# A decoder block with gathered experts: last values product moved behind two branch products, queries and residual re-ordered

### What is the reference?

```python
q, k_cmp, ... , gate_nsa, gate_mla = split(rms_norm(h, g1) @ w_in)
y_nsa = nsa_attention(...) @ w_branch_nsa         # compressed, selected and window attention
y_mla = mla_attention(...) @ w_branch_mla
merged = sigmoid(gate_nsa) * y_nsa + sigmoid(gate_mla) * y_mla
h = h + merged @ w_out
x = rms_norm(h, g2)
q = (x @ w_query).reshape(T, 8, 2, 128)           # one query of 256 columns for each of 8 heads
s1, s2 = q[:, :, 0] @ sub_keys_1.T, q[:, :, 1] @ sub_keys_2.T
(v1, i1), (v2, i2) = top_k(s1, 16), top_k(s2, 16)
top_s, e = top 16 of v1[:, None] + v2[None, :], with the expert i1 * 128 + i2
g = softmax(top_s)
hdn = gelu(sum_d(expert_down[e] * x))             # one dot for each token, head and expert
h = h + sum(g * hdn * expert_up[e])               # weighted sum of gathered rows
out = rms_norm(h, gf)
```

### What does the change do?

TensorE: `values(5)` (latent attention, tile 1) leaves the attention loop and stands behind `branch(1, 0)` and `branch(1, 1)`; it writes bank 3 instead of bank 5 and reads its turned probabilities from two new places in `pool_bd`. The turning back of x (`back`) follows it, then `branch(1, 2)` and `branch(1, 3)`, and only then query 1 with `queryT(1)` and `key_scores(1)`. `queryT(2)` and `key_scores(2)` go behind the first and second weighing, queries 3 and 4 two slots later. ScalarE: `outputT_copy(3)` goes behind the first query's copy, the Tanh of step 0 ahead of the copies of query 2, which stand among the diagonals; the squares of tile 1 move from step 0 to step 1. VectorE: the last pieces of the search for step 1 are done in step 1 behind its coefficients instead of in step 0; the search for step 2 begins after dot 2 with three pieces a dot; the residual of tile 1 goes from dot 0 to dot 12 of step 1. The load of the query weights waits for the turned probabilities and the fifth values product instead of the fourth output copy. `diag`, `cof` and the buffers around them change places in `pool_bd`.

```diff
--- before.py
+++ after.py
@@ -220,6 +220,7 @@
         keyT = [in_b(256) for _ in range(2)]
         val = [in_b(2, P) for _ in range(2)]
         qm = in_b(8, 256).rearrange("p (j e) n -> p j e n", e=2)
+        at[0] += 256
         vml = in_b(2, 512)
         VBD = in_b(512)
         xsum4 = in_b(4, P)
@@ -233,8 +234,10 @@
         sums = sb("sums", 56)
         mxs = sb("mxs", 8)
         assert at[0] <= 6400, at[0]
+        PT_sb += [view(pool_bd, 1024 * n, 1024) for n in range(2)]
         at[0] = 0
 
+        diag = in_b(DIAGS, P)
         q_tok = in_b(256)
         q_T = in_b(256)
         top_v = in_b(2, TOP)
@@ -246,11 +249,12 @@
         ts_v = in_b(TOP)
         ab_f = in_b(2, TOP)
         r12 = in_b(2, TOP)
-        soft, cof = (in_b(STEPS * TOP) for _ in range(2))
+        soft = in_b(STEPS * TOP)
         hdn, dots = in_b(TOP), in_b(TOP)
         gel = in_b(3, TOP)
-        diag = in_b(DIAGS, P)
         d_stat = in_b(16)
+        assert at[0] <= 4352
+        cof = in_b(STEPS * TOP)
         assert at[0] <= 5376
         top_i = sb("top_i", 32, U32)
         pos_i = sb("pos_i", 16, U32)
@@ -325,16 +329,20 @@
             group, j = n // 4, n % 4
             if UNITS[n][1] == 0:
                 return PT_sb[(0, 1, None, None, 0, None)[group]], j
-            return PT_sb[{2: (2, 0), 3: (1, 2), 5: (1, 0)}[group][j // 2]], j % 2
+            return PT_sb[{2: (2, 0), 3: (1, 2), 5: (3, 4)}[group][j // 2]], j % 2
 
         def turned_after(n):
 
             group, pair = n // 4, n % 4 // 2
-            return (0, 0, (0, 1)[pair], (2, 3)[pair], 3, (4, 5)[pair])[group]
+            return (0, 0, (0, 1)[pair], (2, 3)[pair], 3, 4)[group]
 
         def out_bank(t):
 
             return banks[4 + t]
+
+        def values_bank(group):
+
+            return banks[3] if group == 5 else out_bank(GROUPS[group][1])
 
         def heads(kind, j):
             return (2 * j, 2 * j + 1) if kind == "mla" else (j, 4 + j)
@@ -511,7 +519,8 @@
             for t in range(2):
                 sp.dma_start(xs[:, t, :], a["x"][tok_rows[t], :]).then_inc(x_back[t], 16)
 
-            sp.wait_ge(ot_cp, 4)
+            sp.wait_ge(pt_mm, len(UNITS))
+            sp.wait_ge(pv_mm, 5)
             query_columns = a["w_query"].rearrange("(k p) n -> p k n", p=P)
             sp.dma_start(wq[:, :, 0:512], query_columns[:, :, 0:512]).then_inc(wq01_in, 16)
             sp.dma_start(wq[:, :, 512:2048], query_columns[:, :, 512:2048]).then_inc(wq_in, 16)
@@ -814,7 +823,8 @@
 
                 t, part = b % 2, b // 2
                 act.wait_ge(pv_mm, (2, 4, 5, 6)[b])
-                copy(oTv[:, 4 * part:4 * part + 4, tok_rows[t]], out_bank(t)[:, :].rearrange("p (a b) -> p a b", a=4)).then_inc(ot_cp, 1)
+                copy(oTv[:, 4 * part:4 * part + 4, tok_rows[t]],
+                     values_bank((0, 2, 4, 5)[b])[:, :].rearrange("p (a b) -> p a b", a=4)).then_inc(ot_cp, 1)
 
             N = len(UNITS)
             read, rest = PARTS + 1, 1
@@ -842,7 +852,6 @@
             assert read > 3 * PARTS and rest == 3
             for n in (N - 2, N - 1):
                 turned_copy(n)
-            outputT_copy(3)
             gate_tanh(3)
 
             def mergedT_copy(t):
@@ -909,13 +918,12 @@
             mergedT_copy(0)
             square_h(0)
             first_query_copy()
+            outputT_copy(3)
             softmax_exp(0)
             query_copy(1)
             queryT_copy(1)
             mergedT_copy(1)
             softmax_exp(1)
-            query_copy(2)
-            queryT_copy(2)
             gelu_tanh(0)
             for s in range(LAST):
                 for k in range(SLOTS):
@@ -923,11 +931,15 @@
                         scaledT_copy(1)
                         back_copy()
                     diagonal(k, s)
+                    if s == 0 and k == 1:
+                        query_copy(2)
+                    if s == 0 and k == 2:
+                        queryT_copy(2)
                 if s == 0:
                     query_copy(3)
                     queryT_copy(3)
+                if s == 1:
                     square_h(1)
-                if s == 1:
                     for half in range(2):
                         act.wait_ge(gain_mm, 2 + half)
                         copy(gfb[:, cols[half]], banks[2 + half][:, :]).then_inc(gain_held, 1)
@@ -1425,35 +1437,38 @@
                 gated(1, n)
             picking = None
             dve.wait_ge(xn_in, 2)
-            for s in range(2):
-                for k in range(SLOTS):
-                    dot(k, s)
-                    if s == 1 and k == 0:
-                        coefficients(0)
-                        softmax(1, 0)
-                        for half in range(2):
-                            residual(1, half)
-                        picking = choose(2, 0)
+            for k in range(SLOTS):
+                dot(k, 0)
+                if k in (3, 5):
+                    gated(1, 2 + (k - 3) // 2)
+                if k == 5:
+                    softmax(0, 0)
+                    picking = choose_by_eight(1)
+                if 5 <= k < 12:
+                    for _ in range(3 if k < 9 else 2):
                         next(picking)
-                    if s == 0 and k in (3, 5):
-                        half = (k - 3) // 2
-                        gated(1, 2 + half)
-                    if s == 0 and k == 5:
-                        softmax(0, 0)
-                        picking = choose_by_eight(1)
-                    if s == 1 and k == SLOTS - AHEAD:
-                        picking = choose(3, 0)
-                        next(picking)
-                    if picking is not None:
+            polynomial(0, 0)
+            for k in range(SLOTS):
+                dot(k, 1)
+                if k == 0:
+                    coefficients(0)
+                    for _ in picking:
+                        pass
+                    softmax(1, 0)
+                if k == 2:
+                    picking = choose(2, 0)
+                if 2 <= k < SLOTS - AHEAD:
+                    for _ in range(3):
                         next(picking, None)
-                        if k < SLOTS - AHEAD or s == 0:
-                            next(picking, None)
-                        if s == 0 and k < 9:
-                            next(picking, None)
-                    if s == 0 and k == SLOTS - 1:
-                        for _ in picking:
-                            pass
-                polynomial(s, 0)
+                if k == SLOTS - AHEAD:
+                    picking = choose(3, 0)
+                    next(picking)
+                if k >= SLOTS - AHEAD:
+                    next(picking)
+                if k == 12:
+                    for half in range(2):
+                        residual(1, half)
+            polynomial(1, 0)
 
             def begin(s, t, picking=()):
 
@@ -1766,7 +1781,7 @@
                                 v = vml[:, c, h * HD:(h + 1) * HD]
                             else:
                                 v = val[0 if kind == "sel" else 1][:, c, e * HD:(e + 1) * HD]
-                            last = mm(out_bank(t)[HALVES[e], j * P:(j + many) * P], v, parts[:, :, e, c, :],
+                            last = mm(values_bank(group)[HALVES[e], j * P:(j + many) * P], v, parts[:, :, e, c, :],
                                       kind == "mla" and j == 0 and c == 0, kind != "sel" and j + many == 4 and c == t)
                 last.then_inc(pv_mm, 1)
 
@@ -1790,7 +1805,7 @@
                 work = []
                 if 2 <= n < N + 2:
                     work.append(lambda: turn(n - 2))
-                if n >= 6 and n % 4 == 2:
+                if 6 <= n < N + 2 and n % 4 == 2:
                     work.append(lambda: values((n - 6) // 4))
                 work.append(lambda: gate_step(gate_upto(n)))
                 if n < N:
@@ -1898,7 +1913,7 @@
             pe.wait_ge(g_dve, 24)
             branch(0, 2)
             branch_part(0, 3, range(2))
-            pe.wait_ge(ot_cp, 4)
+            pe.wait_ge(ot_cp, 3)
             mergedT(0, 0)
             branch_part(0, 3, range(2, 4))
             pe.wait_ge(wo_in, 16)
@@ -1919,13 +1934,14 @@
             first_query(1, 1)
             pe.wait_ge(qd_cp, 1)
             key_scores(0)
-            back(0, xn_in)
             branch(1, 0)
             branch(1, 1)
+            values(5)
+            back(0, xn_in)
+            branch(1, 2)
+            branch(1, 3)
             query(1)
-            branch(1, 2)
             queryT(1)
-            branch(1, 3)
             key_scores(1)
             for half in range(2):
                 mergedT(1, half)
@@ -1934,8 +1950,6 @@
                     w_out_part(1, half, ks)
             pe.wait_ge(wq_in, 16)
             query(2)
-            queryT(2)
-            key_scores(2)
 
             def weigh_turn(t, k, s):
 
@@ -1968,15 +1982,19 @@
 
             for k in range(SLOTS - 1):
                 weigh(k, 0, start=k == 0)
```

(12 more changed lines are left out.)

### What did one profiled run look like?

How to read it: one execution, slowest core, us unless ns; L and a number is a source line. 1 busy time by engine, 2 the same in 40 slices (tenths; PEclk the granted TensorE clock), 3 DMA queues, 4 the chain that set the end, 5 groups by cost and what they waited for, 6 DMA issues and landing times.

```text
span 863.5 us, 9303 instructions
## 1 busy us (share of the span) xinstructions
PE 755.4 (87%) x2473; PEld 391.3 (45%) x2473; DVE 564.3 (65%) x1502; ACT 180.2 (21%) x563; POOL 576.0 (67%) x716
## 2 busy tenths in 40 slices
PE   9999999999998978788888888887879797777786
PEld 6988768556554424244333434343434242222232
DVE  2565686239999767676767666667676666765445
ACT  2134455111212021122202030202020202122021
POOL 6886451017767777777777777777777777777770
PEclk9999999999999999999999999999999999999999
DMA  8848450669999999999999999999999999999997
GB/s 303 230 136 244 157 234 5 242 244 371 409 368 412 409 409 410 410 410 410 408 410 409 410 409 410 410 410 408 410 410 409 410 410 409 409 409 409 409 409 286
DMA packets 99488, 308.39 MB, mean 357 GB/s; under 512 B 18505, under 2 KB 23425, under 8 KB 99457
## 3 DMA queue, kind: packets, MB, share of 16 engines
q0 software_dynamic: 73728, 268.47, 78.2%
q1 hardware_dynamic: 24656, 39.39, 13.8%
q10 hardware_dynamic: 1072, 0.16, 0.1%
HBM read 306.41 MB, written 1.05 MB: 356 GB/s over the span
## 4 chain that ended last, share of the span: by engine, by line
PE 32%; DMA 29%; POOL 24%; issue 10%; DVE 4%; ACT 1%; DVEq 0%; POOLq 0%; ACTq 0%
PE bank L1527 28%; POOL region_w L646 17%; DMA region_w<-in_expert_up,chosen 15%; DMA region_w<-in_expert_down,chosen 11%; POOL gates L646 3%; DMA pool_bd<-in_expert_down,chosen 3%; PE xn_ps L1527 2%; POOL pool_bd L646 2%; POOL dn_spare L646 2%; PE bank L1530 2%; DVE region_w L1390 1%; DVE gates L1390 1%; DVE region_q L1164 0%; PE xn_ps L1530 0%; DVE pool_bd L1390 0%
## 5 line engine op out<-in xcount | busy, mean ns | idle before, releaser
L1527 PE MATMUL bank<-region_w,pool_bd 128*128 128x512 f32 (+2 forms) x1006 | 473.2, 598 | 97.1 <-DMA region_w<-in_expert_up,chosen 90.3
L1527 PEld LDWEIGHTS bank<-region_w,pool_bd 128*128 128x128 f32 x1006 | 174.7, 189 | 366.8 <-issue 294.0
L646 POOL DMA_INDIRECT region_w<-in_expert_up,chosen x250 | 235.9, 944 | 82.4 <-issue 59.0
L1390 DVE CUSTOM_DVE_ANT_0 region_w<-xn_ps,region_w 128x1024 f32<-128x1024 f32 x128 | 156.5, 1224 | 101.1 <-DMA region_w<-in_expert_down,chosen 100.7
L646 POOL DMA_INDIRECT region_w<-in_expert_down,chosen x128 | 120.7, 943 | 40.8 <-issue 31.7
L1390 DVE CUSTOM_DVE_ANT_0 gates<-xn_ps,gates 128x1024 f32<-128x1024 f32 x64 | 78.2, 1223 | 37.6 <-DMA gates<-in_expert_down,chosen 34.1
L907 ACT ACTIVATE pool_bd<-ident,pool_bd 128x128 f32<-128x128 f32 x251 | 78.5, 389 | 77.0 <-PE bank L1527 53.6
L646 POOL DMA_INDIRECT gates<-in_expert_down,chosen x64 | 60.2, 941 | 23.4 <-issue 16.5
L710 ACT ACTIVATE pool_bd<-bank 128x256 f32<-128x256 f32 (+3 forms) x49 | 19.0, 389 | 267.4 <-PE bank L1527 243.2
L1527 PE MATMUL bank<-region_q,oT 128*128 (+1 forms) x240 | 54.2, 379 | 0.0
L1527 PEld LDWEIGHTS bank<-region_q,oT 128*128 128x128 f32 x240 | 45.7, 190 | 12.5 <-issue 7.2
(11 more groups left out here) (288 smaller groups left out, 786.7 us busy)
## 6 DMA issues: line engine op xcount, KB each, us to landing
region_q<-in_w_in SPq DMA_DIRECT2D x4, 2048.0 KB, 9.0
region_q<-in_w_query SPq DMA_DIRECT2D x1, 6144.0 KB, 23.4
region_w<-in_expert_up,chosen POOLq DMA_INDIRECT x250, 13.8
region_w<-in_w_out SPq DMA_DIRECT2D x1, 3072.0 KB, 21.0
x_sb<-in_x SPq DMA_DIRECT2D x4, 512.0 KB, 4.2
region_q<-in_w_in SPq DMA_DIRECT2D x2, 1024.0 KB, 10.9
region_q<-in_w_in SPq DMA_DIRECT2D x16, 128.0 KB, 3.1
region_w<-in_wb_nsa SPq DMA_DIRECT2D x2, 1024.0 KB, 16.2
```

The lines of the kernel that those rows point to most:

```text
L646: pool.indirect_dma_start(out=row, out_offset=None, in_=table, in_offset=bass.IndirectOffsetOnAxis(ap=of_slot(chosen, s, k), axis=0)).then ...
L1390: dve.tensor_tensor_reduce(out=row, in0=xn_ps[:, :], in1=row, scale=1.0, scalar=0.0, op0=ALU.mult, op1=ALU.add, accum_out=hdn[:, k:k + 1]) ...
L1527: return pe.matmul(out_, lhsT, rhs, start=start, stop=stop)
```

### What were the times without the change?

| | us |
|---|---|
| median of 3 runs | 865.38 |
| lowest, highest | 864.97, 865.65 |
| the profiled execution's own time | 865.59 |
| span of the profile | 863.5 |
| PE busy | 755.4 (87%) |
| DVE busy | 564.3 (65%) |
| POOL busy | 576.0 (67%) |
| ACT busy | 180.2 (21%) |

### What happened to the run time?

Run time stayed within half a per cent, up by 0.14%.

| | before | after |
|---|---|---|
| median, us | 865.28 (38 runs) | 866.65 (38 runs) |
| lowest, highest, us | 864.06, 866.79 | 865.25, 867.33 |
| ratio, 95% interval | | 1.0014 [1.0009, 1.0019] |
| profiled execution's own time, us | 865.59 | 865.77 |
| span of the profile, us | 863.5 | 863.6 |

The kernel is 1.37 us slower: little, but clear of the noise. The two profiled executions differ by only 0.18 us, less than single runs of one kernel spread, so the spans prove nothing here; the profiles are read for where engines wait, and the medians for the time.

The account below looks back on a forecast made before the run. The kernel was taken as bound by DMA after about 262 us. The start's gain of at most 2.0 us becomes a lag at VectorE and starving grows by about 1 us: 865.4 + 0.9 = 866.3 us, 80% range 862.8 to 868.6.

Parts of the forecast that it names:

- The first gather goes up to 2.0 us earlier: At the start of the gathers: with the values product behind two branch products, first gather at about 190.2 instead of 192.16 us.
- VectorE waits from 207.2 to 210.2 us for key scores 1: In step 0: VectorE ends six dots, gates and softmax by about 207.2 us, then waits until 210.2 us.
- the lead becomes a lag: At VectorE's search for step 1, begun at 209.11 us before: a lead of 2 us turns into 1.1 us late.
- Key scores 2 make VectorE wait another 1 us: In step 1: key scores 2, now behind two weighings, hold VectorE up by about 1 us more.
- dots 5 to 9 of step 1 come 1 to 1.4 us later: In step 1, where GpSimd already waits for dots: these dots were expected some 1 to 1.4 us later.
- The starving grows by about 1 us: In step 1, where DMA ran at 314 GB/s instead of the usual 410: about 1 us more of DMA starving.
- The sum, +0.9 us: Whole kernel: 865.4 + 0.9 = 866.3 us; a time within 0.2% of before had chance 0.52.
- The other side: Rival: the earlier start outlasts the step, DMA's backlog covering VectorE's wait, about 863.0 us; faster by over 0.2% had 0.25.
- The other half of this way: In the rival to the forecast: the spread queries remove half of the 2.2 us of DMA starving.

### Why was the prediction right, and where its steps were off?

The main cause of the slowdown: VectorE, whose program takes the search of step 1 ahead of the next dots, stood idle for 2.94 us (206.8 to 209.73 us) until TensorE had made key scores 1, and GpSimd, which needs the buffers that the dots free, stopped for 2.90 us. With nothing changed but two dots put ahead of that search, and its pieces taken four and three a dot instead of three and two so that they end at the same dot, TensorE's order untouched, the kernel took 865.28 us against 865.12 before, a ratio of 1.0000 [0.9991, 1.0009], where the change as made has 1.0014 [1.0009, 1.0019]. The intervals touch at their ends, but the difference of the ratios, 0.0014, is more than their half-widths give together (0.0010, an estimate from 0.0005 and 0.0009). From the other side, the moved values product with query 1 behind all four branch products, and the steps as before, gave 866.51 us, and the re-ordered steps alone 865.09 us (865.12 before).

Two things made the key scores late for VectorE. The change took the values product, 1.97 us of TensorE, from ahead of the first gather, but not from ahead of key scores 1: it only stands on the other side of the gather. So VectorE came 2.1 us earlier to key scores that did not come earlier; before, 0.6 us had lain between their end (208.52 us) and its search (209.11 us). And query 1 behind all four branch products made them 1.4 us later, 0.94 us of it in two waits for ScalarE's copies that no product covers any more. With 2.1 - 0.6 + 1.4 = 2.9 us the whole wait is accounted for, and by this count about half of it came with the early start itself: with query 1 put ahead of the last two branch products the key scores were back at their old moment, and VectorE still stood idle for 1.96 us, now for these two products; that kernel took 865.72 us, with an interval from no loss to the whole loss.

The account of all kernels. Stops of GpSimd between the first gather and 265 us, those of over 0.4 us, each less the ordinary 0.3 us between issues, are summed. The lead is 2.1 us for the kernels with the early start: counted from the start of the first product with `w_in`, their first gathers go at 182.53 to 182.57 us, those of the two others at 184.64 and 184.65 us.

| kernel | stops, us | stops less lead, against before, us | median against before, us |
|---|---|---|---|
| before | 3.40 | 0 | 0 |
| the change | 6.83 | +1.3 | +1.37 |
| values product and query 1 moved, steps as before | 6.75 | +1.3 | +1.39 |
| steps re-ordered, start as before | 3.48 | +0.1 | -0.03 |
| the change, search behind dot 7 | 5.72 | +0.2 | +0.16 |
| the change, query 1 ahead of the last two branch products | 5.82 | +0.3 | +0.60 |
| search behind dot 7, and a down row issued earlier | 5.50 | 0.0 | +0.03 |

The sum follows the medians within 0.3 us, for the change itself within 0.1 us. The short comparisons are uncertain by 0.8 us each, so the agreement can't be tested more finely.

Point by point:

- *The first gather goes up to 2.0 us earlier, since 1.97 us of TensorE leave its way.* Right: 2.1 us, counted from the first product with `w_in`, which began at 7.52 us before and at 7.33 us after.
- *VectorE waits from 207.2 to 210.2 us for key scores 1, and the lead becomes a lag.* The wait is right: forecast 3.0 us, measured 2.94. The lag of the search was forecast as 1.1 us and was 0.8 us counted from the same product (209.73 against 209.11 us in the profiles).
- *Key scores 2 make VectorE wait another 1 us, and dots 5 to 9 of step 1 come 1 to 1.4 us later.* The first was 0.76 us. The second holds for three of the five: counted as above, dot 5 began 0.1 us earlier than before and dot 6 0.3 us later, dots 7 to 9 1.0 us later (dot 7 at 249.05 against 248.22 us in the profiles), since three pieces of 0.72 us each now stand between dots 6 and 7. There GpSimd stops for 2.17 us, 0.84 us before.
- *The starving grows by about 1 us, in step 1.* Its size in the DMA is right: 266 GB/s between 250 and 255 us where it was 314, and 0.40 MB or 1.0 us less from 245 to 260 us. In the stops of GpSimd step 1 grew by 1.6 us.
- *The sum, +0.9 us.* Measured +1.37 us (ratio 1.0014), inside the range and within 0.2%, which had been given the largest chance. That the sum came so near is in part luck: it took what happened ahead of step 1 as worth nothing. In GpSimd's stops less the lead, the waits up to up row 4 cost 0.5 us net (2.6 less 2.1), the stop before up row 8, whose buffer the first weighing frees, gave 0.7 us back, step 1 cost 1.6 us. The first two nearly cancelled. With the values product and query 1 moved alone, nothing cancelled: the stop before up row 8 was 2.58 us instead of 1.70, step 1 was as before, and that kernel was 1.39 us slower.
- *The other side: the DMA's backlog covers VectorE's wait.* It did not: after the stop the DMA moved 321 and 363 GB/s in two stretches of 5 us where it had moved 411 and 410. The lead of 0.88 MB shrank by 0.78 MB there. The other half of this way, that the spread queries remove starving, came in part: with query 2 turned among the weighings the stop before up row 8 shrank from 1.70 to 0.98 us, and to the ordinary 0.30 us where the start is as before.

Even without that wait the start brings nothing that could be measured. With the search put behind dot 7, GpSimd stopped for 2.57 us before up row 4, waiting for TensorE's output product; with one more down row issued ahead of that stop it halved, and a stop of 1.14 us appeared before up row 8. The first took 865.28 us against 865.12, the second 865.30 against 865.27, both with a ratio of 1.0000 [0.9991, 1.0009].

A gather's row on GpSimd ends after 0.94 us, while in the kernel before the gathers into `region_w` between 205 and 275 us landed 5.6 to 8.6 us after their issue. The Trainium skill, "Perfetto Trace Analysis", section "DMA Instruction — SWDGE (GPSIMD)", says that the end which the profiler gives is that of the descriptors' making and not of the data's moving; the trace agrees. So the stops are read on GpSimd and their price in the windows of the DMA that follow.

### What carries over to other kernels?

A stream of transfers that starts earlier gains little unless what frees its buffers comes earlier too: work moved behind the start of the stream may still stand ahead of the next thing that the stream needs. Follow the lead from stop to stop, and compare the sum of the issuer's stops with the lead. A wait in the program of an engine that also frees buffers holds back the buffers as well; work that is ready, here two dots, belongs ahead of it. When work is moved behind something else, look at the pair of copies and turns behind it: here 0.94 us of waiting that other products had covered was exposed once nothing was left to put between.

### What did the runs show of the hardware that was not expected?

A stop of the issuing engine reaches the DMA late and spread out. GpSimd stopped from 209.9 to 212.8 us, and the DMA ran at 392, 321 and 363 GB/s in the three stretches of 5 us from 210 us on; a stop from 218.4 to 221.0 us showed as 347 GB/s from 220 to 225 us and 314 from 225 to 230 us. Of the 2.6 us by which the first exceeds the ordinary gap, the DMA had lost 1.9 us against the kernel before by 225 us; the rest is put down to gathers that were already on their way. A stop is hardly made good afterwards: without stops GpSimd issues a row of 512 KB every 1.24 us, which is 423 GB/s and only 3% more than the 410 GB/s that the DMA moves.

The first 8 us of an execution vary. In all seven profiles the first block of TensorE starts at 1.58 or 1.59 us, but the eight turning products of x that follow take 1.08 to 1.91 us, and the first product with `w_in` starts between 6.97 and 7.86 us. What sets this stays open. Everything up to the first gather moves along: the five kernels with the same program up to there have their first gather between 189.53 and 190.43 us, but 182.53 to 182.57 us behind the start of that product. Moments of two profiles are compared from such an event on and not from the start of the span.
